# Modulation strips as half groups of 512 columns, and a 512-column up product in the second feed-forward

## What was changed

Sixteen full groups of 512 columns, each in two halves of 512 rows, now come first, then four strips of 256 columns. Groups 0 to 4 and the first half of group 5 are worked on in f = 0, one half a step, ahead of the hidden product; the second half of group 5 during the gate projections behind f = 0; groups 6 to 15 in f = 1, none in its last step; and four strips (three before) in f = 2. The loops of f = 0 on VectorE and of the loads take two steps a turn. The up product of f = 1 is `gemm_wide`.

```diff
-ADA_UNITS = FSTEP
-ADA_TAIL = (9 * D - 256 * FSTEP - 512 * FSTEP) // 256
-MOD_AT = [0, 2 * FSTEP, 6 * FSTEP, 9 * KT]
+ADA_GROUPS, ADA_TAIL = 16, 4
+MOD_AT = [0, 20, 64, 9 * KT]
+ADA_FIRST = 6
...
-        is_wide = [(0, 1, 1), (0, 0, 1)]
+        is_wide = [(0, 1, 1), (0, 1, 1)]
...
+            def ada_half(g, r):
+                if not (isinstance(g, int) and g == 0):
+                    sp.wait_ge(sem(f"ada{r}_used"), g)
+                c = slice(512 * g, 512 * g + 512) if isinstance(g, int) else bass.ds(512 * g, 512)
+                sp.dma_start(kview(adar[r], 4), adaw[:, 4 * r:4 * r + 4, c]).then_inc(sem(f"ada{r}_loaded"), 16)
...
-                    ada_unit(0)
+                    ada_half(0, 0)
+                    ada_half(0, 1)
...
+                if b == FFN1:
+                    with sp.Fori(0, 4) as m:
+                        for r in range(2):
+                            step(2 * m + (1 + r), False)
+                            ada_half(m + 1, r)
...
                 if j == 0:
-                    ada_unit(FSTEP - 1)
-            ada_group(0, 0)
-            ada_group(0, 1)
+                    ada_half(5, 1)
+            ada_half(ADA_FIRST, 0)
+            ada_half(ADA_FIRST, 1)
...
-                if j < 2:
-                    ada_group(FSTEP - 1, j)
...
+            def conv_step(b, i, g, r):
+                last = isinstance(i, int) and i == FSTEP - 2
+                conv(0, b + 2, i, 1)
+                lo(b + 5, i)
+                ada_piece(g, r)
+                hidden(0, b + 3, i, 1)
+                if last:
+                    hidden_lo(0, i, 1, 2)
+                    return
+                lo(b + 6, i)
+                lo(b + 7, i)
+                hidden_lo(0, i, 1)
...
-                piece(f, i, 0)
+                if f == 2 or not last:
+                    piece(f, i, 0)
                 hidden(f, b + 3, i, 1)
                 if last:
                     hidden_lo(f, i, 1, 2)
-                    piece(f, i, 1)
...
                 if f == 0:
                     conv(f, b, 0, 0)
+                    ada_piece(0, 0)
...
                 lo(PGATE + j + 2)
+                if j == 1:
+                    ada_piece(5, 1)
...
-                pe.wait_ge(sem("ada_part"), (FSTEP, 2 * FSTEP, 2 * FSTEP + ADA_TAIL)[f])
+                pe.wait_ge(sem("ada_part"), (5, ADA_GROUPS, ADA_GROUPS + ADA_TAIL)[f])
```

More of the change, by code:

```diff
@@ L391, in _ @@
             adaw = A["ada_w_2"][0].rearrange("(k p) n -> p k n", p=P)
[L393 to L405, removed]
+            def ada_half(g, r):
[3 more added lines that the diff above has]
+                sp.dma_start(kview(adar[r], 4), adaw[:, 4 * r:4 * r + 4, c]).then_inc(sem(f"ada{r}_loaded"), 16)
             def ada_tail(v):
-                ada(2 * FSTEP + v, MOD_AT[2] + 2 * v)
+                sp.wait_ge(sem("ada0_used"), ADA_GROUPS + v)
+                c0 = 512 * ADA_GROUPS + 256 * v
+                sp.dma_start(kview(adar[0], KT), adaw[:, :, c0:c0 + 256]).then_inc(sem("ada0_loaded"), 16)
             def ffn(b, w1, w3, w2, piece, peel):
@@ L430, in ffn, with last_half @@
                     step(i)
-                with sp.Fori(peel, FSTEP - 2) as i:
-                    step(i, peel == 1)
+                if b == FFN1:
[3 more added lines that the diff above has]
+                            ada_half(m + 1, r)
+                else:
+                    with sp.Fori(peel, FSTEP - 2) as i:
+                        step(i, peel == 1)
                 step(FSTEP - 2, peel == 1)
                 load(b + 32, rows2(b + 32, w2, 256 * (FSTEP - 1)))
-            def unit(i, n):
+            def last_half(i, n):
                 if n == 2:
-                    ada_unit(i)
+                    ada_half(5, 0)
             def group(i, n):
                 if n:
-                    ada_group(i, n - 1)
+                    ada_half(i + ADA_FIRST, n - 1)
             def tail(i, n):
@@ L447, in tail @@
                     ada_tail(i)
-            ffn(FFN1, A["w_ffn_gate"][0], A["w_ffn_up"][0], A["w_ffn_down"][0], unit, 1)
+            ffn(FFN1, A["w_ffn_gate"][0], A["w_ffn_up"][0], A["w_ffn_down"][0], last_half, 1)
             load(PLE, [(kview(raw[PLE % 3], 2), A["w_ple"][0].rearrange("(k p) n -> p k n", p=P))])
@@ L540, in norm @@
                     act.wait_ge(sem("mean1_ready"), 1)
-                    a_.activation(rootv[:, :], psX[:, 0, 0:S], ACT.Ln, bias=eps).then_inc(sem("final_ln"), 1)
-                    act.wait_ge(sem("final_ln"), 1)
+                    a_.activation(rootv[:, :], psX[:, 0, 0:S], ACT.Ln, bias=eps).then_inc(sem("final_ready"), 1)
+                    act.wait_ge(sem("final_ready"), 1)
                     a_.activation(rootv[:, :], rootv[:, :], ACT.Exp, scale=-0.5).then_inc(sem("final_ready"), 1)
@@ L1358, in conv, with ada_sums @@
                 ins.then_inc(sem("conv_ready"), 1)
[L1360 to L1367, removed]
+            def ada_sums(r, ks, acc, first):
+                w = kview(adar[r], ks)
                 for k in range(ks):
                     c = condT[:, 4 * r + k:4 * r + k + 1]
-                    if r == 0 and k == 0:
+                    if first and k == 0:
                         ins = v_.tensor_scalar(acc, w[:, k, :], c, None, ALU.mult)
@@ L1376, in ada_piece, with ada_parted, ada_last @@
                 ins.then_inc(sem(f"ada{r}_used"), 1)
[L1377 to L1383, removed]
+            def ada_parted(acc, n, dst):
+                link(v_.transpose(ada_t[:, 0:n], acc))
+                v_.tensor_reduce(dst, ada_t[:, 0:n].rearrange("p (b k) -> p b k", k=32), AXX, ALU.add).then_inc(sem("ada_part"), 1)
+            def ada_piece(g, r):
+                dve.wait_ge(sem(f"ada{r}_loaded"), 16 * g + 16)
+                if r:
+                    dve.wait_ge(sem("ada0_used"), g + 1)
+                elif isinstance(g, int) and g == 0:
+                    dve.wait_ge(sem("cond_ready"), 1)
+                acc = adacc[:, 0:512]
+                ada_sums(r, 4, acc, r == 0)
+                if r:
+                    dve.wait_ge(sem("ada1_used"), g + 1)
+                    ada_parted(acc, 512, ada_parts[:, 16 * g:16 * g + 16] if isinstance(g, int) else ada_parts[:, bass.ds(16 * g, 16)])
+            def ada_last(v):
+                dve.wait_ge(sem("ada0_loaded"), 16 * (ADA_GROUPS + v) + 16)
+                acc = adacc[:, 0:256]
+                ada_sums(0, KT, acc, True)
+                dve.wait_ge(sem("ada0_used"), ADA_GROUPS + v + 1)
+                c0 = 16 * ADA_GROUPS + 8 * v
+                ada_parted(acc, 256, ada_parts[:, c0:c0 + 8])
             def hidden(f, nb_, i, first):
@@ L1403, in piece @@
             def piece(f, i, part):
-                if f == 0 and part:
-                    ada_piece(i + 1)
                 if f == 1:
-                    ada_piece(i + 1 + FSTEP, part, 4, i + 1)
+                    ada_piece(i + 1 + ADA_FIRST, part)
                 if f == 2 and part and isinstance(i, int) and i + 1 < ADA_TAIL:
-                    ada_piece(i + 1 + 2 * FSTEP)
+                    ada_last(i + 1)
+            def conv_step(b, i, g, r):
[10 more added lines that the diff above has]
+                hidden_lo(0, i, 1)
             def step(f, b, i):
                 last = isinstance(i, int) and i == FSTEP - 2
[L1415 to L1418, removed]
+                gate_sum(f, i)
                 lo(b + 5, i)
-                piece(f, i, 0)
+                if f == 2 or not last:
+                    piece(f, i, 0)
                 hidden(f, b + 3, i, 1)
@@ L1460, in ffn @@
                 if f == 0:
[L1461 to L1471, removed]
-                assert chain[0] - start == links, (chain[0] - start, links)
-                chain[0], chain[1], chain[2] = start + links * (FSTEP - 2), 0, 0
-                step(f, b, FSTEP - 2)
+                    conv_step(b, 0, 0, 1)
+                    links, turns = 15, 4
+                    start, chain[1] = chain[0], links
+                    with dve.Fori(0, turns) as m:
+                        chain[2] = m
+                        for r in range(2):
+                            conv_step(b, 2 * m + (1 + r), m + 1, r)
+                else:
+                    peel = (0, 0, ADA_TAIL - 1)[f]
+                    for i in range(peel):
+                        step(f, b, i)
+                    links, turns = (0, 7, 0)[f], FSTEP - 2 - peel
+                    start, chain[1] = chain[0], links
+                    with dve.Fori(peel, FSTEP - 2) as i:
+                        chain[2] = i
+                        step(f, b, i)
+                assert chain[0] - start == links, (chain[0] - start, links)
+                chain[0], chain[1], chain[2] = start + links * turns, 0, 0
+                if f == 0:
+                    conv_step(b, FSTEP - 2, 5, 0)
+                else:
+                    step(f, b, FSTEP - 2)
                 if f == 2:
@@ L1533, in _ @@
```

(4 more changed lines are left out.)

## The computation

```python
x = x + conv_glu(rmsnorm(x, norm_ffn_g[i]), w_ffn_gate[i], w_ffn_up[i], ffn_conv_w[i], ffn_conv_b[i], w_ffn_down[i])
gate = jax.nn.sigmoid(rmsnorm(x, norm_ple_g[i]) @ w_ple_gate[i])
x = x + (p[i] @ w_ple[i]) * gate
return rmsnorm(x, final_norm_g)
...
mod = (jax.nn.silu(c) @ ada_w[l] + ada_b[l]).reshape(B, N_SUBLAYERS, 3, D_MODEL)
h = modulate(x, norm_g[l, 0], mod[:, 0, 0], mod[:, 0, 1])
x = x + 0.5 * mod[:, 0, 2][:, None, :] * swiglu(h, ffn1_w1[l], ffn1_w3[l], ffn1_w2[l])
...   # mixer with mod[:, 1, :], then a third feed-forward with mod[:, 2, :]
```

## Where the time went without the edit

| | before |
|---|---|
| time, median of 3 | 1007.86 us (1007.78 to 1008.65) |
| span of the profiled execution | 1008.1 us |
| TensorE matmul busy | 970.1 us, 96% |
| VectorE busy | 818.2 us, 81% |
| ScalarE busy | 513.6 us, 51% |
| moved by DMA | 199.86 MB, mean 198 GB/s |

### Its profile

One profiled execution on the slowest core, in us unless ns is written; L12 is line 12 of the kernel. 1 busy time (PEld: TensorE's weight loads), 2 busy tenths in 40 slices (PEclk: granted clock), 3 DMA queues, 4 the chain that ended last, 5 costly groups with the idle time before them and its releaser, 6 DMA issues.

```text
span 1008.1 us, 17772 instructions
## 1 busy us (share of the span) xinstructions
PE 970.1 (96%) x6971; PEld 900.9 (89%) x6975; DVE 818.2 (81%) x1224; ACT 513.6 (51%) x625; POOL 23.2 (2%) x19
## 2 busy tenths in 40 slices
PE   6989979999999999999999998999999999999998
PEld 6989847899999999999999998988889998888886
DVE  6797984799989889799989898888984859765655
ACT  4788255543343445644443436646556464444442
POOL 1000000200000001000000000000000010000000
PEclk9999999999999999999999999999999999999999
DMA  7763321577877766469988884553332456755541
GB/s 240 226 188 126 126 84 49 173 238 238 262 253 246 242 217 219 158 238 319 333 311 302 311 281 113 180 167 126 126 125 98 166 184 223 258 199 186 189 167 42
DMA packets 163162, 199.86 MB, mean 198 GB/s; under 512 B 13232, under 2 KB 138154, under 8 KB 163114
## 3 DMA queue, kind: packets, MB, share of 16 engines
q1 hardware_dynamic: 163114, 199.20, 59.6%
HBM read 198.13 MB, written 1.05 MB: 198 GB/s over the span
## 4 chain that ended last, share of the span: by engine, by line
PE 67%; DVE 18%; ACT 5%; issue 5%; SPq 2%; DMA 2%; POOL 0%; DVEq 0%; ACTq 0%
PE psX L1815 11%; PE psX L1850 11%; PE psX L1810 6%; PE psX L1811 6%; DVE wlo L993 4%; PE psA L1810 3%; PE psA L1815 3%; PE psA L1811 3%; ACT whi L510 2%; PE psX L1820 2%; PE psX L1878 2%; PE psX L1888 2%; PE psA L1827 2%; PE psA L1828 2%; PE psX L1822 2%
## 5 line engine op out<-in xcount | busy, mean ns | idle before, releaser
L993 DVE TENSOR_TENSOR wlo<-raw,whi 128x2048 fp32r<-128x2048 f32 x151 | 346.1, 2293 | 76.3 <-ACT whi L510 75.9
L510 ACT CAST whi<-raw 128x2048 fp32r<-128x2048 f32 x150 | 285.8, 1908 | 173.0 <-PE psA L1815 67.0
L1810 PE MATMUL psX<-hboth,whi 128*128 128x256 f32 x720 | 176.3, 285 | 0.6 <-ACT scr L611 0.6
L1811 PE MATMUL psX<-hboth,whi 128*128 128x256 f32 x720 | 174.8, 283 | 0.0
L1815 PE MATMUL psX<-hboth,wlo 128*128 128x256 f32 x1200 | 156.0, 283 | 0.0
L1815 PEld LDWEIGHTS psX<-hboth,wlo 128*128 128x128 f32 x1200 | 151.2, 192 | 2.3
L1810 PEld LDWEIGHTS psX<-hboth,whi 128*128 128x128 f32 x720 | 138.4, 192 | 1.7 <-ACT scr L611 0.8
L1811 PEld LDWEIGHTS psX<-hboth,whi 128*128 128x128 f32 x720 | 138.4, 192 | 0.3 <-issue 0.2
L1850 PE MATMUL psX<-hboth,whi 128*128 128x512 f32 x480 | 114.4, 391 | 0.0
L1373 DVE SCALAR_TENSOR_TENSOR adacc<-scr,small,adacc 128x256 f32<-128x256 f32 (+1 forms) x175 | 105.4, 602 | 5.8
L1850 PEld LDWEIGHTS psX<-hboth,whi 128*128 128x128 f32 x480 | 88.8, 188 | 17.7
(11 more groups left out here) (374 smaller groups left out, 1705.9 us busy)
## 6 DMA issues: line engine op xcount, KB each, us to landing
raw<-in_ffn_w SPq DMA_DIRECT2D x66, 1024.0 KB, 5.1
scr<-in_ada_w SPq DMA_DIRECT2D x36, 1024.0 KB, 7.2
raw<-in_w_in SPq DMA_DIRECT2D x33, 1024.0 KB, 5.7
raw<-in_w_ffn_gate SPq DMA_DIRECT2D x11, 1024.0 KB, 5.1
raw<-in_w_ffn_up SPq DMA_DIRECT2D x11, 1024.0 KB, 5.3
raw<-in_w_ffn_down SPq DMA_DIRECT2D x11, 1024.0 KB, 4.9
raw<-in_w_out SPq DMA_DIRECT2D x8, 1024.0 KB, 5.1
raw<-in_w_ple_gate SPq DMA_DIRECT2D x4, 1024.0 KB, 5.6
```

The source lines that it names most:

```text
L510: a_.copy(whi[b % 3][:, :], raw[b % 3][:, :]).then_inc(sem("hi_ready"), 1)
L993: v_.tensor_tensor(wlo[b % 3][:, :], raw[b % 3][:, :], whi[b % 3][:, :].bitcast(F32), ALU.subtract).then_inc(sem("lo_ready"), 1)
L1810: pe.matmul(dst, wh, xh, start=start, stop=False, skip_group_check=True)
L1811: pe.matmul(dst, wh, xl, start=False, stop=False, skip_group_check=True)
```

## On the chip

The kernel now needs 0.99% more time.

The changed kernel takes 1018.48 us (median of 4, 1017.25 to 1019.00) against 1008.08 us for the kernel before (median of 4, one run more than in the table ahead of the change): ratio 1.0099, 95% interval 1.0086 to 1.0111. The forecast was 1005.1 us.

What follows compares the result with a forecast made beforehand. TensorE was taken to set the time where the change acts; terms 1.7 + 1.8 + 1.7 - 1.7 - 0.7 = 2.8 us gained gave 1005.1 us, 8 times in 10 between 1003.0 and 1007.6.

Steps and rivals of the forecast that it cites:

- The half strip moved behind it puts about 4.6 us among the gate projections: 1.7 us lost: Gate projections after the first feed-forward: 4.6 us of added VectorE work against some 3.9 us of waits, 1.7 us lost.
- Up products, 1.7 us gained: Second feed-forward's steps: ten 512-column up products take 5.56 instead of 5.76 us each, counted as 1.7 us gained.
- The rival in which VectorE sets the step: Second feed-forward: VectorE cannot absorb the added sum; step about 17.6 us, 1012 us with late half strip; slower: chance 0.09.
- End of the second feed-forward, 1.8 us gained: End of second feed-forward: without the last strip's VectorE work, the fold no longer holds up TensorE, about 1.8 us gained.
- First feed-forward, 1.7 gained and 0.7 lost: First feed-forward: x finished perhaps 1.7 us sooner; half strip ahead of first hidden product and early strip load lose 0.7.
- The fourth tail strip, free: Added fourth tail strip: costs nothing, since a late step leaves VectorE over 2 us.

## Afterwards

### Why the prediction was wrong

The forecast was 2.8 us faster, with a chance of 0.09 for slower; the kernel became 10.4 us slower (ratio 1.0099). The main cause is one wait in the queue of loads. The half strip that the change moves among the gate projections shares a buffer with a strip for the second feed-forward; that strip's load waits 20.5 us for VectorE to finish, and the second feed-forward's first weights, queued behind it, go out at 408.2 us instead of 396.1. With that load alone issued behind those weights the gate projections took 33.6 us instead of 44.7 and the kernel was level with before (ratio 0.9999); the kernel before with such a wait and no other edit was 1.0095 times as slow.

- **"The half strip moved behind it puts about 4.6 us among the gate projections: 1.7 us lost."** This is the step that failed. It priced the strip as time on VectorE, found nearly enough idle time there, and stopped. The work itself cost 0.6 us, less than forecast; what it released late cost 11.1. The load order was in the diff, and the question not asked was what stands behind a load that waits for the moved work.
- **From that wait to the time lost.** ScalarE's cast of the late chunk stood ahead of a sigmoid and waited 13.1 us for it; TensorE then stood for 8.5 us, and its granted clock was 0.75 on the mean from 417 to 432 us. With the casts and subtractions of the late chunks moved behind the gate projections, these and the second feed-forward together went from 237.2 to 234.8 us only, where the kernel with only the load moved back took 226.1. There the cast of a late chunk stood ahead of the next norm in ScalarE's order instead, and TensorE waited 6.7 us for that. What late weights cost with no cast ahead of urgent work was not measured.
- **Up products, 1.7 us gained.** Right: the steps went from 17.09 to 16.89 us, and the wide (512-column) product was worth 1.75 us on top of the strips. VectorE's added sum fitted into its wait for a cast, which fell from 1.11 to 0.30 us in the last step. The rival in which VectorE sets the step did not come: TensorE was busy for all of the 16.89 us. But the forecast did not see that this gain needs the other one: alone in the kernel before, the product saved 1.55 us up to the last gate product and lost 2.1 behind it, where VectorE's last strip still held TensorE: 0.7 by the added sum ahead of the strip's end, the rest at a lower clock.
- **End of the second feed-forward, 1.8 us gained.** Right in kind, smaller: 1.14 us with the strips alone. TensorE's wait for the last strip was only 1.08 us in the kernel before, so there was hardly more to gain.
- **First feed-forward, 1.7 gained and 0.7 lost.** The measured sum is 0.47 us lost, not 1.0 gained. The start lost 1.30 us, since the first half strip holds the first hidden product, for which TensorE waits; the end gained 0.83. With that half strip moved behind the first hidden product, and multiply-adds of the other half at the end, the stage took 196.98 us: the 1.30 us came back, and the added multiply-adds cost 0.01.
- **The fourth tail strip, free.** Right: 191.01 us from the last norm to the end, 191.04 before.
- **Not foreseen: 1.3 us in the mixer, which no line of the change touches.** VectorE stands still there for 0.29 us with no wait that the profile shows, TensorE's gap grows from 1.36 to 1.7 us, and its clock falls. Sixteen idle memsets far ahead in VectorE's program removed the stop (the mixer took 201.15 us; the same kernel without them 201.51 with the stop at full clock, and the changed one 202.53 with the stop and the lower clock), so it goes with where the instructions stand. That it is a late refill of code was not shown.

The interval of the forecast (1003.0 to 1007.6 us) held only the terms on the compute engines. Without the queue's wait and the two badly placed half strips the kernel runs at 0.9974 of before (0.9965 to 0.9983), about 2.6 us faster: the forecast's size, but for a kernel that was not the one submitted, and with other terms (the gate projections, forecast at 1.7 us lost, lose nothing there, and the gains are smaller).

### What to carry to other kernels

When work moves, ask which load waits for it and what is queued behind that load; a wait of an idle issuing engine costs nothing until urgent weights stand behind it. Put loads that wait for a late buffer behind those that do not. Price two gains that end at the same place together: here the wide product was worth nothing until the last strip no longer held the end of the stage.

### What the hardware showed

Behind some short gaps TensorE's granted clock fell, which lengthened the work after them. The windows of the kernel after around the mixer's stop, where TensorE comes back from a gap of 1.74 us:

```profile
735.00:738.00 3.00, 1.33 (x9) 0.79 (x7) 2.86 (x8) 2.03 (x2) 0.00 (x0) 1.00 0.87 334
738.00:742.00 4.00, 3.93 (x21) 3.93 (x22) 3.76 (x13) 0.48 (x1) 0.00 (x0) 0.57 0.01 4
742.00:746.00 4.00, 4.00 (x32) 3.22 (x32) 3.22 (x9) 1.44 (x5) 0.00 (x0) 1.00 0.13 16
```

From 739 to 742 us the granted clock is 0.50, the 1.2 GHz level, so the mean of 0.57 is mostly that; the other level is 2.4 GHz. A gap of the same length (1.73 us) in the kernel with both half strips moved left the clock at 1.00, and the gap of 1.36 us in the kernel before did too, so the length of the gap alone does not decide it, and the same stop may or may not cost a us.

In the Trainium skill, "TensorE: Matmul & The Clock Gate", section "Loop structure matters more than you think", a long wait for a DMA between matmuls sends the clock down. The gate projections agree: the late load, handed on by ScalarE, left TensorE idle for 8.5 us, and behind that 256-column matmuls ended every 0.21 us instead of every 0.12.

The 0.29 us stop goes when sixteen instructions are put ahead of it. The Trainium skill, "Runtime: NRT & Kernel Launch", section "Instruction fetch mechanics", says that an engine's code is refilled in blocks of 256 instructions, mostly hidden; a stop that goes when 16 instructions are added is in line with a block boundary that was not hidden, but no run here shows the fetch itself.
